# Own tile first in the scan stage, its product right behind the page tiles, the off-diagonal part of y last

**Profiler page.** The page is one execution under the profiler, slowest core; times in us unless marked ns, Lnnn a source line. Parts: engine busy times, 40 slices in busy tenths (PEclk is TensorE's granted clock), DMA queues, the critical chain, the costliest instruction groups (busy, mean ns, idle before and its releaser), DMA issues. The chain is left out here.

```text
span 490.8 us, 7803 instructions; the slowest of 8 cores (484.9 to 490.8 us)
## 1 busy us (share of the span) xinstructions
PE 459.3 (94%) x3182; PEld 400.2 (82%) x3182; DVE 236.6 (48%) x497; ACT 171.7 (35%) x363; POOL 17.8 (4%) x42
## 2 busy tenths in 40 slices
PE   0999999999988998999999799798899999999997
PEld 0999999998536787788888546476799999999996
DVE  2974277786825555565665724655345112111111
ACT  4985542245436465643454222244112000000000
POOL 0000300000052200000000000000000000000000
PEclk9999999987989998999999977799899999999999
DMA  7962021143269600000000000599997589872001
GB/s 193 326 172 100 2 61 36 32 124 134 97 82 205 144 17 12 1 1 2 0 12 0 1 1 1 155 310 331 333 351 264 195 304 315 315 269 87 2 1 43
DMA packets 14156, 61.78 MB, mean 126 GB/s; under 512 B 5589, under 2 KB 6759, under 8 KB 10471
## 3 DMA queue, kind: packets, MB, share of 16 engines
q1 hardware_dynamic: 13400, 56.56, 35.2%
q0 software_dynamic: 720, 4.72, 4.6%
HBM read 60.30 MB, written 0.98 MB: 125 GB/s over the span
## 5 line engine op out<-in xcount | busy, mean ns | idle before, releaser
L1871 PE MATMUL ps<-f_nT,f_wgu 128*128 128x129 f32 x704 | 80.9, 274 | 0.4 <-DVE f_nT L1754 0.3
L1871 PEld LDWEIGHTS ps<-f_nT,f_wgu 128*128 128x128 f32 x704 | 79.6, 191 | 0.8 <-DVE f_nT L1754 0.8
L559 PE MATMUL ps<-p_w_hi,p_x_hi 128*128 128x296 f32 (+5 forms) x104 | 35.8, 344 | 11.8 <-DVE p_w_lo L453 11.8
L559 PE MATMUL ps<-p_x_hi,p_w_hi 128*128 128x384 f32 (+3 forms) x136 | 44.2, 325 | 0.0
L559 PE MATMUL ps<-p_x_hi,p_w_lo 128*128 128x384 f32 (+3 forms) x136 | 44.1, 324 | 0.0
L559 PE MATMUL ps<-p_x_lo,p_w_hi 128*128 128x384 f32 (+3 forms) x136 | 44.0, 323 | 0.0
L1882 PE MATMUL ps<-f_pr,f_wdn 128*128 128x129 f32 x352 | 40.9, 274 | 0.0
L1882 PEld LDWEIGHTS ps<-f_pr,f_wdn 128*128 128x128 f32 x352 | 40.1, 191 | 0.0
L1683 ACT ACTIVATE f_pr<-f_pr 128x258 f32<-128x258 f32 x11 | 4.6, 418 | 97.9 <-DVE f_pr L1764 97.9
L1286 PE MATMUL ps<-e_wup_hi,k_latT_hi 128*128 128x512 f32 (+1 forms) x80 | 35.2, 440 | 0.5 <-DVE k_latT_lo L1080 0.5
L559 PE MATMUL ps<-p_w_lo,p_x_hi 128*128 128x296 f32 (+5 forms) x104 | 34.8, 334 | 0.0
(11 more groups left out here) (386 smaller groups left out, 828.7 us busy)
## 6 DMA issues: line engine op xcount, KB each, us to landing
f_wgu<-w_gu SPq DMA_DIRECT2D x11, 2048.0 KB, 12.7
f_wdn<-w_dn SPq DMA_DIRECT2D x11, 1024.0 KB, 6.7
f_wout<-w_out SPq DMA_DIRECT2D x1, 4096.0 KB, 17.8
p_x_raw<-xT SPq DMA_DIRECT2D x4, 768.0 KB, 13.5
e_heads_a<-w_units SPq DMA_DIRECT2D x6, 512.0 KB, 4.6
p_raw_w<-w_units SPq DMA_DIRECT2D x3, 512.0 KB, 6.4
p_raw_q<-w_units SPq DMA_DIRECT2D x3, 512.0 KB, 6.8
e_heads_a<-w_uq SPq DMA_DIRECT2D x1, 1152.0 KB, 5.8
```

The lines of the kernel that those rows point to most:

```text
L559: ins = pe.matmul(dst, *((ws, xs) if turned else (xs, ws)), start=first and m == 0, stop=last and m == 2)
L1871: ins = pe.matmul(ps[:, ff_bank(i, half), b * TK:(b + 1) * TK], wgu[i % RING][:, k, cols], nT[:, k, :], start=(k == 0), stop=(k == KD - 1))
```

**Old kernel.**

| what | us |
|---|---|
| time, median of 3 runs (lowest to highest) | 492.13 (490.70 to 493.72) |
| the profiled execution's own time | 492.58 |
| its span on the slowest core (all cores) | 490.8 (484.9 to 490.8) |
| PE, DVE, ACT busy over the span | 459.3, 236.6, 171.7 |
| last product of the page tiles ends (slowest core) | 273.86 |
| last DVE instruction of `keys_block` ends | 309.88 |
| first matmul of `finish_block` starts | 312.28 |

**Reference program.**

```python
def ssd_scan(x, dt, A, Bm, Cm, h0, chunk):
    ...
    scores = jnp.einsum('bcihn,bcjhn->bcijh', Ch, Bh) * Lmat * dtc[:, :, None, :, :]
    y_diag = jnp.einsum('bcijh,bcjhp->bcihp', scores, xf)
    decay = jnp.exp(acs[:, :, -1:, :] - acs)
    states = jnp.einsum('bcjhn,bcjh,bcjhp->bchpn', Bh, decay * dtc, xf)
    ...
    y_off = jnp.einsum('bcihn,bchpn,bcih->bcihp', Ch, h_in, jnp.exp(acs))
    return (y_diag + y_off).reshape(b, l, h, p), h_final
...
    y = y + d_skip.astype(jnp.float32)[:, None] * xs.astype(jnp.float32)
    y = y.reshape(b, t, SSD_WIDTH) * jax.nn.silu(z.astype(jnp.float32))
...
def update(carry, k, v, mask):
    ...
    m_new = jnp.maximum(m, jnp.max(sc, axis=-1))
    p = jnp.exp(sc - m_new[..., None])
```

**Patch.** The scan takes the tiles in the order own, meta, 1 to 7. The own tile is turned beside page tile 30, its B copied beside tile 31, and VectorE makes its three weighted copies of x (for the state, for the diagonal product, for the skip) beside tiles 31 and 32, where the last norm of the sample's SSD output (`sample_normed`) was; that moves behind the own tile's y. The own tile's eight diagonal products stand right behind the last page product, y's diagonal and skip parts are added early, the meta scores are cut in two groups of four, and y's off-diagonal part comes in last. PSUM banks and tile homes move accordingly (the softmax of the sample from bank 4 to bank 5, the own state to bank 4).

```diff
--- before.py
+++ after.py
...
-    xs, xdt, y = [part(heads_a, i * SW, SW) for i in range(3)]
+    y, xdt, xs = [part(heads_a, i * SW, SW) for i in range(3)]
...
+    scan = [LAST] + list(range(LAST))
+    AT_OWN = 256
+    def scan_x(p):
+        return ps[0:chunk(scan[p]), 7 if p == 0 else 1 + 2 * (p % 2), :]
+    def scan_b(p):
+        return ps[0:chunk(scan[p]), 2 * (p % 2), 0:P]
...
+            def scan_bn(p):
+                R = chunk(scan[p])
+                act.wait_ge(S["bT_ready"], p + 1)
+                if p >= 2:
+                    act.wait_ge(S["state_step"], p - 1)
+                act.activation(bn[p % 2][0:R, :], scan_b(p), ACT.Copy).then_inc(S["bn_done"], 1)
...
+                if t == 31:
+                    scan_bn(0)
...
+            scan_bn(1)
...
-            for t in range(NT):
...
-                if t == LAST:
...
-                    ins.then_inc(S["st_in_done"], 1)
...
-                    act.activation(xs[:, :], ps[:, t % 2, :], ACT.Copy).then_inc(S["xs_done"], 1)
-                if t == 3:
...
-                if t == 2:
...
+            scan_bn(2)
+            act.wait_ge(S["meta_ready"], 1)
+            act.activation(g.pm[:, :, :].rearrange("p h j -> p (h j)"), ps[:, 4, 0:H * META], ACT.Copy).then_inc(S["meta_taken"], 1)
+            scan_bn(3)
+            act.wait_ge(S["dsc_less"], 1)
+            act.activation(dsc[:, :, :], dsc[:, :, :], ACT.Exp, scale=SCALE).then_inc(S["dp_done"], 1)
+            scan_bn(4)
+            act.wait_ge(S["og_ready"], 1)
...
+            ins.then_inc(S["og_done"], 1)
+            scan_bn(5)
+            scan_bn(6)
+            act.wait_ge(S["ol_ready"], 1)
...
+            scan_bn(7)
+            scan_bn(8)
+            act.wait_ge(S["state_step"], NT)
+            for h in range(SG):
+                half = slice(h * SN, (h + 1) * SN)
+                ins = act.activation(st_in[half, h * GW:(h + 1) * GW], ps[half, 6, 0:GW], ACT.Copy)
+            ins.then_inc(S["st_in_done"], 1)
...
+            def scan_weights(p):
+                R = chunk(scan[p])
+                dve.wait_ge(S["xT_ready"], p + 1)
+                if p == 0:
...
+                if p >= 2:
+                    dve.wait_ge(S["state_step"], p - 1)
+                dve.tensor_tensor(out=by_head(xw[p % 2][0:R, :]), in0=by_head(scan_x(p)), in1=bc(wj[0:R, scan[p], :], SP_, 2),
+                                  op=ALU.mult).then_inc(S["xw_done"], 1)
+            def own_inputs():
+                scan_weights(0)
+                dve.tensor_tensor(out=by_head(xdt[:, :]), in0=by_head(scan_x(0)), in1=bc(dt[:, DM, LAST, :], SP_, 2), op=ALU.mult)
+            def own_skip():
+                dve.tensor_tensor(out=by_head(xs[:, :]), in0=by_head(scan_x(0)), in1=bc(g.d_skip[:, :], SP_, 2), op=ALU.mult).then_inc(S["own_taken"], 1)
             beside = {2: own_sums, 4: masked_cb, 6: gates, 9: lambda: decays(0), 14: lambda: decays(1), 18: own_weights, 20: sample_state,
-                      24: sample_output, 28: sample_squares, 31: sample_normed}
+                      24: sample_output, 28: sample_squares, 31: own_inputs, 32: own_skip}
...
+            ins.then_inc(S["dsc_taken"], 1)
             key_sums(KT_ - 1)
+            dve.wait_ge(S["dsc_taken"], 1)
...
-            scan_tile(0)
-            scan_tile(1)
+            scan_weights(1)
...
             dve.tensor_reduce(dm[:, :], dsc[:, :, :].rearrange("p t h -> p h t"), AXX, ALU.max).then_inc(S["dm_done"], 1)
-            scan_tile(2)
+            scan_weights(2)
             dve.wait_ge(S["dmT_ready"], 1)
-            chain(dve, dve.tensor_reduce(dm8[:, P:P + 1], ps[0:H, 4, 0:P], AXX, ALU.max))
+            chain(dve, dve.tensor_reduce(dm8[:, P:P + 1], ps[0:H, 5, 0:P], AXX, ALU.max))
...
             dve.wait_ge(S["gm_ready"], 1)
...
-            for t in range(3, NT):
...
-                if t == 3:
...
+            scan_weights(3)
+            dve.wait_ge(S["dp_done"], 1)
...
+            scan_weights(4)
+            dve.wait_ge(S["own_taken"], 1)
+            dve.wait_ge(S["yd_ready"], 1)
+            dve.tensor_tensor(out=y[:, :], in0=xs[:, :], in1=ps[:, 7, :], op=ALU.add).then_inc(S["y_own"], 1)
+            dve.wait_ge(S["meta_taken"], 1)
...
+            sample_normed()
+            scan_weights(5)
+            scan_weights(6)
+            dve.wait_ge(S["dtot_ready"], 1)
...
+            scan_weights(7)
+            scan_weights(8)
+            dve.wait_ge(S["oc_ready"], 1)
...
             dve.wait_ge(S["st_in_done"], 1)
...
-            dve.wait_ge(S["xs_done"], 1)
-            dve.tensor_tensor(out=xdt[:, :].rearrange("p (h x) -> p h x", x=SP_), in0=xs[:, :].rearrange("p (h x) -> p h x", x=SP_),
-                              in1=bc(dt[:, DM, LAST, :], SP_, 2), op=ALU.mult).then_inc(S["xdt_done"], 1)
+            dve.tensor_tensor(out=fst[:, :], in0=fst[:, :], in1=ps[:, 4, AT_OWN:AT_OWN + GW], op=ALU.add).then_inc(S["fst_done"], 1)
+            dve.wait_ge(S["oss_ready"], 1)
...
             dve.wait_ge(S["yo_ready"], 1)
-            dve.tensor_tensor(out=by_head(y[:, :]), in0=by_head(ps[:, 3, :]), in1=bc(esums[:, S_ACS], SP_, 2), op=ALU.mult)
-            dve.wait_ge(S["xdt_done"], 1)
...
+            dve.wait_ge(S["y_own"], 1)
+            chain(dve, dve.tensor_tensor(out=by_head(xs[:, :]), in0=by_head(ps[:, 3, :]), in1=bc(esums[:, S_ACS], SP_, 2), op=ALU.mult))
...
-
+            dve.wait_ge(S["z_silu"], 2)
+            dve.scalar_tensor_tensor(out=g.ys[:, :], in0=y[:, :], scalar=0.5, in1=zt[0][:, :], op0=ALU.mult, op1=ALU.mult)
...
-            dve.wait_ge(S["yd_ready"], 1)
-            chain(dve, dve.tensor_tensor(out=y[:, :], in0=y[:, :], in1=ps[:, 2, :], op=ALU.add))
...
-            beside = {2: own_cb, 7: lambda: spread(0), 12: lambda: spread(1), 17: sample_x, 22: sample_y, 26: sample_squares}
+            def scan_turn(p):
+                R, cols = chunk(scan[p]), tile_cols(scan[p])
+                if p == 0:
+                    pe.wait_ge(S["sss_done"], 1)
+                elif p <= 2:
+                    pe.wait_ge(S["dksq_done"], KT_ - 2 + p)
+                if p >= 2:
+                    pe.wait_ge(S["bn_done"], p - 1)
+                if p >= 3:
+                    pe.wait_ge(S["xw_done"], p - 1)
+                for j in range(XT):
+                    ins = pe.transpose(scan_x(p)[:, j * P:(j + 1) * P], conv[:, j, cols], ident)
+                ins.then_inc(S["xT_ready"], 1)
+                pe.transpose(scan_b(p), conv[:, XT, cols], ident).then_inc(S["bT_ready"], 1)
+            def scan_step(p):
+                R = chunk(scan[p])
+                pe.wait_ge(S["xw_done"], p + 1)
+                pe.wait_ge(S["bn_done"], p + 1)
+                for h in range(SG):
+                    half = slice(h * SN, (h + 1) * SN)
+                    dst = ps[half, 4, AT_OWN:AT_OWN + GW] if p == 0 else ps[half, 6, 0:GW]
+                    ins = pe.matmul(dst, bn[p % 2][0:R, half], xw[p % 2][0:R, h * GW:(h + 1) * GW], start=(p <= 1), stop=(p == 0 or p == NT - 1))
+                ins.then_inc(S["state_step"], 1)
+            def meta_scores(first):
+                for u in range(first, first + 4):
+                    ins = pe.matmul(ps[:, 4, u * META:(u + 1) * META], g.qT[:, u, :], g.kT[:, u, 0:META], start=True, stop=True)
+                return ins
+            beside = {2: own_cb, 7: lambda: spread(0), 12: lambda: spread(1), 17: sample_x, 22: sample_y, 26: sample_squares, 30: lambda: scan_turn(0)}
...
                 if t in beside:
                     beside[t]()
...
-            def scan_step(t):
...
-                bank, first, last = (7, True, True) if t == LAST else (6, t == 0, t == LAST - 1)
...
-            pe.wait_ge(S["dksq_done"], KT_)
-            scan_turn(0)
-            for t in range(NT):
-                if t + 1 < NT:
-                    scan_turn(t + 1)
-                scan_step(t)
-                if t == 1:
-                    pe.wait_ge(S["dm_done"], 1)
...
-                if t == 2:
...
-                if t == 3:
...
+            scan_turn(1)
+            pe.wait_ge(S["att_done"], 1)
+            pe.wait_ge(S["own_taken"], 1)
+            for h in range(SH):
+                ins = pe.matmul(ps[:, 7, h * SP_:(h + 1) * SP_], seg[:, h, :], xdt[:, h * SP_:(h + 1) * SP_], start=True, stop=True)
+            ins.then_inc(S["yd_ready"], 1)
+            pe.wait_ge(S["dsc_taken"], 1)
+            scan_step(0)
+            scan_turn(2)
...
+            meta_scores(0)
+            scan_step(1)
+            pe.wait_ge(S["dm_done"], 1)
+            pe.transpose(ps[0:H, 5, 0:P], dm[:, :], ident).then_inc(S["dmT_ready"], 1)
+            meta_scores(4).then_inc(S["meta_ready"], 1)
+            scan_turn(3)
+            pe.wait_ge(S["dmd_done"], 1)
+            pe.matmul(ps[:, 5, 0:H], c["ones"][0:H, :], dm8[:, 0:H], start=True, stop=True).then_inc(S["gm_ready"], 1)
+            scan_step(2)
+            scan_turn(4)
+            pe.wait_ge(S["dp_done"], 1)
...
```

(178 more changed lines are left out.)

13 lines of the change are left out of this document (removed).

**Outcome.** Faster: a run takes 1.2% less time than it did.

The changed kernel took 485.69 us (median of 4 runs, 484.58 to 486.90), against 492.80 us of the kernel before (4 runs, 490.70 to 493.72): ratio 0.9883, 95% interval [0.9844, 0.9922]. Run again unaltered on another occasion it gave 0.9903 [0.9869, 0.9937]. The quotient of the two medians, 0.986, lies within the interval. Some executions of every kernel here fall into a slower state with a lower clock on a die, and all times and ratios are those of the others. The profiled execution took 484.58 us.

A forecast was written before the change was run, and what follows sets the result against it. The stage ahead of the barrier was held bounded by TensorE's order of work, short softmax waits and a serial tail. Tail 2.0 plus front 1.6 gave 3.6 us off 492.13, so 488.5 us; range 486.0 to 491.0.

The forecast's parts named there:

- VectorE's three copies delay the maximum by 0.9 us: Scan front: VectorE's three copies beside the page tiles delay the softmax maximum about 0.9 us, leaving a 1.5 to 2 us wait.
- Both dips remain: Two low-clock stretches of the scan stage, granted clock 0.63 and 0.50, were expected to remain, in somewhat other places.
- the price of a dip within a window: Within two 5 us windows the dips cost 1.9 and 2.5 us of TensorE time; one dip more would cost about 2.5.
- 1.6 us from the front: Scan front: the weighted sum of the latents, which started at 286.89, was expected near 285.3, so 1.6 us earlier.
- the own tile's turning: Page tiles: turning the own tile there was expected to cost some 0.8 us of TensorE.
- 2.0 us from the end: Scan stage's serial tail: own product, copy of x and weightings leave it; 7.4 us falls to some 5.3, saving about 2.0.
- What follows the barrier only shifts: Work behind the barrier that ends the scan stage only shifts with that stage; no gain or loss of its own.
- Half the meta scores ahead of the link: Scan front: only half the meta scores stand ahead of the softmax's next link; part of the front's 1.6 us.

**Why the kernel became faster, and where the prediction went wrong.**

The prediction was a gain of 3.6 us, to 488.5 us: 2.0 from the serial end of the scan stage, 1.6 from its front, and two dips of TensorE's clock that stay as they are. The kernel took 485.69 us against 492.80 (0.9883 [0.9844, 0.9922]; run again, 0.9903 [0.9869, 0.9937]). By the ratio that is 486.4 us where the prediction started from 492.13, so at the fast end of its range of 486.0 to 491.0, and it is the outcome (faster by over 1%) that got a chance of 0.22 against 0.74 for a smaller change. The direction was right, the size too small, and two steps of the reasoning wrong. That the time still fell within the range is no proof of the mechanism: 1.2 to 2.0 of the 3.5 us gained ahead of the weighted sum came by the clock, which the sum held at nothing.

**The main cause.** Behind the last page tile the changed kernel is 5.2 us shorter (mean of 8 cores; 4.4 in a second profile). The larger part, 3.5 us, lies between that tile and the weighted sum of the latents, 18.65 us before and 15.11 after; the smaller, 2.2 us, in the end of the stage. The larger part has two causes, the new order itself and TensorE's granted clock.

The order: own product, own state step and half of the meta scores now stand in waits, and half of the meta scores and one state step less stand behind the maximum of the sample's softmax, where every link waits for the one before. With dummy transposes in the waits of both kernels, the clock was 1.00 in this stretch, on all cores in the kernel before and on five of eight in the changed one, and it took 15.50 us in the old order and 13.2 in the new one: 2.3 us. On the one core whose clock was nearly the same in both kernels (0.84 and 0.82), it went from 17.30 to 15.80 us, 1.5 us.

The clock gave the rest, 1.2 us by the first of these counts and 2.0 by the second; the runs do not give one split. Before, TensorE waited 0.69 and 1.18 us (and on some cores 0.68 more) ahead of the maximum. About then its clock fell to half (the mean over the stretch was 0.72 on a core where it is 0.87 now), and the serial links behind the maximum ran slowly. That the low clock costs this much was shown from both sides: sixteen dummy transposes in the waits of the kernel before, nothing else changed, held the clock at 1.00, took the stretch from 18.65 to 15.50 us and the kernel to 0.9957 [0.9929, 0.9985]; six dummy transposes in the one wait that the changed kernel has left (0.80 us) took its stretch from 14.96 to 13.89 us. A move that leaves the waits helps little: the meta scores of four heads and one state step moved in the kernel before, without filling those waits, took the stretch to 17.45 us and the kernel to 0.9980 [0.9956, 1.0005], in which no gain is shown.

**"VectorE's three copies delay the maximum by 0.9 us": wrong.** The maximum's transpose came 10.18 us behind the last page score before and 10.00 us after. The norm of the sample's output left the same place, and VectorE had gaps there (before, on one core, 0.89, 0.31 and 0.74 us ahead of its sums in the last page tiles; after, 0.88, 0.52 and 0.16). So the wait ahead of the transpose was 0.80 us, not 1.5 to 2.

**"Both dips remain": the step that failed.** The second did (2.71 us lost before, 2.64 after, between the weighted sum and the copy of the input state). The first lost 4.79 us before and 2.12 after, an upper bound as idle time counts too. The prediction read the clock of one core in two 5 us windows, where it was 0.63 and 0.50. That core was the mildest of the eight in the front (2.8 us lost; the others 3.7 to 6.0), so the rows understated what there was to win, and on that core the loss did remain (2.9 us after). The prediction did name the price of a dip within a window, 1.9 and 2.5 us, and left it out of the sum.

**"1.6 us from the front": mis-sized.** Measured 3.5 us on the mean of the cores, of which the own tile's turning takes 0.5 us back in the page tiles (69.11 to 69.64 us; predicted 0.8), so 3.0. On the core that the prediction was read from it was 1.5 less 0.5, so 1.0 us. The difference of 2.0 us between the two is the clock on the other cores, the term that the sum put at nothing.

**"2.0 us from the end": right.** From the copy of the input state to VectorE's last step it went from 7.39 to 4.84 us on the profiled core (predicted 5.3, where its terms add up to 5.2 to 5.7; the off-diagonal product, counted at 1.5 to 2.0 us, took 1.13), and to the gating of y from 5.70 to 3.45 us on the mean of the cores (5.6 to 3.4 on the seven that kept their clock there; on the profiled core some 0.8 us of the gain is clock). With the own product put back behind the off-diagonal product it was 4.83 us, and 4.5 on the seven cores in full clock, so that product is 1.1 to 1.4 us of it. The rest, the copy of x and its weightings, is the difference and was not tried alone.

**"What follows the barrier only shifts": nearly.** The last block up to the feed-forward part took 52.56 us before, 53.11 and 53.79 after: 0.6 to 1.2 us were given back there, with a loss to the clock of 1.41, 2.40 and 3.07 us. With the own product put back late it was 51.75 us with 0.33 us lost. So a part of what the stage saved was lost to the clock behind the barrier in these profiles. Whether the change causes that is not shown: within one execution of the kernel before, the loss there was 0 on three cores and 5.0 us on one.

**"Half the meta scores ahead of the link": right, and worth more than it seemed.** The meta scores of all eight heads behind the maximum, nothing else changed, made the stretch 1.83 us longer, for 0.96 us of work.

What stays open: which of the moves holds the clock. Putting the own product back late left TensorE idle for 2.44 instead of 0.80 us ahead of the maximum, and yet the stretch grew by only 0.33 us; the own state step and the turn without its wait were not tried alone. Nor are waits the whole of it: the second dip came, on one core of the kernel before, behind some 6 us in which TensorE waited nowhere (24 products of 0.25 us with 8 columns each, two state steps and two turns), and four transposes took 1.10 us there.

The clock had two levels in these rows: four transposes took 0.60 to 0.66 us at the one and 1.09 to 1.12 us at the other (2.4 and 1.2 GHz). The Trainium skill, "TensorE: Matmul & The Clock Gate", in the section "Part 1: The HAM clock gate", says that "the default state is throttled, and activity releases the throttle"; the runs with dummy transposes agree with it, 4.79 us of loss to none.

**What to carry to other kernels.**

Take work out of a serial chain first: that gain, 1.5 to 2.3 us here, needs no clock. Then, where TensorE waits several times shortly ahead of such a chain, look at the granted clock behind those waits, on all cores: work moved into them can be worth more than its own length, and a move that leaves the waits may bring nothing. Before moving anything, a few dummy transposes in the waits tell in one run what the clock is worth there. Follow the gain to the end of the program, since a part of it can be lost again to a later dip.

**What the runs showed of the hardware that was not expected.**

- With waits of 0.69 and 1.18 us in a row and TensorE at work between them, the clock fell to half; 16 dummy transposes in them kept it at 1.00 over 15.5 us on all eight cores. One single wait of 2.44 us, in the new order with the own product put back late, cost less (2.59 us lost against 4.79) than those.
- Added work made the kernel before faster: with the sixteen dummy transposes it took 0.9957 [0.9929, 0.9985] of its time. Six of them in the changed kernel, 0.87 us of TensorE, made the stretch around them 1.1 us shorter.
- Cores that run the same instructions differ: in one execution of the changed kernel the loss between the last page tile and the weighted sum was 0.9 us on one core and 2.9 on two others.
